# A two-layer diffusion backbone: the mixer's products in another order, with the convolution's taps between the low halves of split weights

**Profile.** How to read it: one execution, slowest core, us unless ns; L and a number is a source line. 1 busy time by engine, 2 the same in 40 slices (tenths; PEclk the granted TensorE clock), 3 DMA queues, 4 the chain that set the end, 5 groups by cost and what they waited for, 6 DMA issues and landing times.

```text
span 2111.2 us, 23689 instructions
## 1 busy us (share of the span) xinstructions
PE 1916.6 (91%) x9110; PEld 1431.0 (68%) x9110; DVE 1405.7 (67%) x1431; ACT 1074.5 (51%) x1009; POOL 29.9 (1%) x53
## 2 busy tenths in 40 slices
PE   4999959869996999869689999999999999999995
PEld 1875444447884874444368888888888888888884
DVE  1446574334455446672458888888988889888896
ACT  2442221234442451221157777777777777777772
POOL 1000010000000000000000000000000000000000
PEclk8999979979998999979879999999999999999998
DMA  9565422445546555313349999999999999999991
GB/s 348 193 233 206 151 85 94 163 159 197 208 180 243 182 182 204 136 40 110 121 170 367 346 352 340 358 364 346 358 343 355 363 333 366 348 356 340 355 367 72
DMA packets 226989, 529.58 MB, mean 251 GB/s; under 512 B 4824, under 2 KB 7328, under 8 KB 226928
## 3 DMA queue, kind: packets, MB, share of 16 engines
q1 hardware_dynamic: 160256, 365.96, 48.0%
q10 hardware_dynamic: 63504, 152.97, 19.8%
q0 software_dynamic: 3168, 9.80, 1.5%
HBM read 526.10 MB, written 2.62 MB: 250 GB/s over the span
## 4 chain that ended last, share of the span: by engine, by line
PE 88%; DVE 6%; ACT 3%; issue 2%; DMA 1%; ACTq 0%; POOL 0%; DVEq 0%; SPq 0%; POOLq 0%
PE ps L813 19%; PE ps L815 19%; PE ps L814 19%; PE ps L746 15%; PE ps L767 2%; PE ps L770 2%; PE ps L769 2%; PE ps L803 2%; PE ps L1146 2%; PE ps L780 2%; DVE arena L1847 1%; PE ps L1174 1%; ACT arena L1267 1%; PE ps L1046 1%; DMA ring<-in_w_mod 1%
## 5 line engine op out<-in xcount | busy, mean ns | idle before, releaser
L2114 DVE TENSOR_TENSOR arena_r<-ring,arena_r 128x2048 fp32r<-128x2048 f32 x224 | 512.0, 2292 | 100.3 <-ACT arena_r L1562 95.5
L1562 ACT ACTIVATE arena_r<-ring 128x2048 fp32r<-128x2048 f32 x224 | 429.0, 1916 | 85.8 <-PE ps L815 85.8
L813 PE MATMUL ps<-arena_r 128*128 128x512 f32 x1128 | 447.4, 397 | 22.4 <-DVE arena_r L1622 14.1
L814 PE MATMUL ps<-arena_r 128*128 128x512 f32 x1128 | 440.6, 391 | 0.0
L815 PE MATMUL ps<-arena_r 128*128 128x512 f32 x1128 | 411.8, 391 | 0.0
L2114 DVE TENSOR_TENSOR ring_r<-ring,ring_r 128x2048 fp32r<-128x2048 f32 x112 | 256.6, 2291 | 42.7 <-ACT ring_r L1562 41.6
L813 PEld LDWEIGHTS ps<-arena_r 128*128 128x128 f32 x1128 | 213.7, 189 | 67.1 <-issue 23.2
L813 PE MATMUL ps<-ring_r,arena_r 128*128 128x512 f32 (+1 forms) x592 | 239.1, 404 | 20.7 <-DVE ring_r L1622 8.3
L815 PEld LDWEIGHTS ps<-arena_r 128*128 128x128 f32 x1128 | 213.3, 189 | 46.5
L814 PEld LDWEIGHTS ps<-arena_r 128*128 128x128 f32 x1128 | 213.5, 189 | 43.8
L1562 ACT ACTIVATE ring_r<-ring 128x2048 fp32r<-128x2048 f32 x112 | 214.7, 1917 | 45.4 <-PE ps L815 43.1
(11 more groups left out here) (237 smaller groups left out, 1940.6 us busy)
## 6 DMA issues: line engine op xcount, KB each, us to landing
ring<-in_moe_w_gate SPq DMA_DIRECT2D x56, 2048.0 KB, 7.7
ring<-in_moe_w_up ACTq DMA_DIRECT2D x48, 2048.0 KB, 7.7
ring<-in_moe_w_down SPq DMA_DIRECT2D x32, 2048.0 KB, 7.7
ring<-in_w_in SPq DMA_DIRECT2D x28, 2048.0 KB, 10.3
ring<-in_w_mod SPq DMA_DIRECT2D x24, 2048.0 KB, 8.2
ring<-in_moe_w_down ACTq DMA_DIRECT2D x24, 2048.0 KB, 7.8
ring<-in_moe_w_up SPq DMA_DIRECT2D x8, 2048.0 KB, 7.7
ring<-in_ffd_w_gate SPq DMA_DIRECT2D x5, 2048.0 KB, 9.9
```

Of the source, the lines that this page charges most:

```text
L813: mm(o_, hi, w_hi[:, n], start=start, stop=False)
L814: mm(o_, hi, w_lo[:, n], start=False, stop=False)
L1562: act_(e_part(j)[0], raw_part(j), ACT.Copy).then_inc(part_hi, 1)
L2114: V.tensor_tensor(w_lo, raw_part(j), w_hi.bitcast(F32), ALU.subtract).then_inc(part_lo, 1)
```

**Old kernel.**

| | before |
|---|---|
| median of 3 runs | 2114.42 us (2113.53 to 2116.68) |
| the profiled execution | 2113.33 us, span 2111.2 us |
| PE / weight loads / DVE / ACT busy | 1916.6 / 1431.0 / 1405.7 / 1074.5 us |
| PE busy, 0 to 52.8 us | 23.70 us, granted clock 0.87 |
| PE busy, 264 to 317 us | 29.32 us, granted clock 0.71 |
| PE busy, 897 to 950 us | 33.89 us, granted clock 0.75 |

**Task.**

```python
h = x * (1 + sc1) + sh1                       # mod = silu(cond) @ w_mod + b_mod
z = h @ w_in                                  # qa, ka, va, ra, gda, qb, kb, vb, cvi, mg
y_a = (rms(gla_bidir(qa, ka, va, gates)) * gla_norm * silu(ra)) @ w_br_gla
y_b = neighbourhood_or_context_attention(qb, kb, vb) @ w_br_na
y_c = silu(LN(depthwise_conv31(a * sigmoid(gt)))) @ w_br_cv
mix = (g0 * y_a + g1 * y_b + g2 * y_c) @ w_out    # g = sigmoid(mg)
x = LN(alpha * x + g1 * mix)
h = x * (1 + sc2) + sh2
x = LN(alpha * x + g2 * ffn(h))               # layer 0: dense SwiGLU; layer 1: top 2 of 8 experts
```

**Change tried.** The units of the convolution's inputs (cva, cvg) come ahead of vb and r. Of 31 taps per layer, one comes behind the low halves of vb, and 24 come in pairs behind the low halves of the parts of r, qk and kb; the last six stand in the first group's GLA and softmax. The context group's softmax gets its own buffers and runs inside GLA. Each modulation unit is cut into its row product (`mod_mm`) and its transposes (`mod_turn`), with other products between; each product for the merge gates is issued by group. The conditioning vectors are loaded in the layout in which they are used, the identity matrix by itself, and the other tables, vectors and x later.

```diff
-MSPLIT = ("v", "vb", "r", "cva", "cvg", "qk", "kb", "qb")
+MSPLIT = ("v", "cva", "cvg", "vb", "r", "qk", "kb", "qb")
...
             for i, name in enumerate(UNITS):
-                if i == 1:
-                    sp.wait_ge(vecs_in, 16 * 14)
+                if name == ("mod", 0, EARLY[-1]):
+                    sp.dma_start(x[:, 0:D], a["x_prompt"][0]).then_inc(x_in, 16)
+                    sp.dma_start(x[:, D:2 * D], a["x_sample"][0]).then_inc(x_in, 16)
+                if name == ("vb", 0):
+                    sp.dma_start(cst[:, P:], a["const_tables"][:, P:]).then_inc(consts_in, 16)
...
+            pe.wait_ge(ident_in, 16)
             for i in EARLY:
-                mod_unit(0, i, mrow)
+                mod_mm(0, i), mod_turn(0, i, mrow)
+                if i == 0:
+                    vectors()
...
-                mgate(0)
-                mod_unit(l, 8, mrow)
+                mgate(0, 0)
+                mod_turn(l, 7, mrow)
+                mgate(0, 1)
+                mgate(1, 0)
                 gla_scores(0)
-                mgate(1)
-                mod_unit(l, 9, mrow)
+                mod_mm(l, 8)
+                mgate(1, 1)
                 gla_states(0)
...
-                lo_unit("kb")
+                early_lo(DFIRST["vb", l] + 3)
+                conv_taps(0, 1)
+                tap = 1
+                for kind in ("r", "qk"):
+                    for j in range(4):
+                        early_lo(DFIRST[kind, l] + j)
+                        conv_taps(tap, tap + 2)
+                        tap += 2
                 await_product(dv, "gda", l)
                 free(V.tensor_copy(gdaT[0:32, :], bank(("gda", l))[0:32, 0:T]), "gda", l)
+                for j in range(4):
+                    early_lo(DFIRST["kb", l] + j)
+                    conv_taps(tap, tap + 2)
+                    tap += 2
...
-                gla_prepare(0)
-                conv_taps(0, 12)
+                gla_args(0)
+                conv_taps(tap, tap + 2)
+                gla_operands(0)
+                conv_taps(tap + 2, tap + 4)
                 gla_mask(0)
                 gla_carry(0)
+                softmax_args(0)
+                conv_taps(tap + 4, TAPS)
+                softmax_scale(0)
+                gla_result(0)
+                gla_args(1)
+                gla_squares(0)
                 gla_norm(0)
-                gla_prepare(1)
-                conv_taps(12, 22)
+                gla_operands(1)
                 gla_mask(1)
                 gla_carry(1)
+                gla_result(1)
+                gla_squares(1)
                 gla_norm(1)
-                conv_taps(22, TAPS)
+                conv_norm()
                 mod_columns(4, 10, 32)
...
-                conv_norm()
-                softmax(0)
-                softmax(1)
+                softmax_args(1)
+                softmax_scale(1)
```

More of the change, by code:

```diff
@@ L113, in mod, with modT @@
     def mod(l, i):
-        p("mod", l, i), p("modT", l, i)
+        p("mod", l, i)
         u(("mod", l, i), ("mod", l, i))
+    def modT(l, i):
+        p("modT", l, i)
     def w_token(l, name):
@@ L120, in w_token, with mg @@
         u((name, l), (name, l, G - 1))
-    def mg(l, n):
-        p("mg", l, 0, n), p("mg", l, 1, n)
-        u((MG[n], l), ("mg", l, 1, n))
+    def mg(l, n, g):
+        p("mg", l, g, n)
+        if g == G - 1:
+            u((MG[n], l), ("mg", l, 1, n))
     for i in EARLY:
-        mod(0, i)
+        mod(0, i), modT(0, i)
     for l in range(DEPTH):
         if l:
-            mod(l, 4)
+            modT(l, 3), mod(l, 4)
         for g in range(G):
@@ L133, in plan @@
             if l and g == 0:
-                mod(l, 5)
+                modT(l, 4), mod(l, 5), modT(l, 5)
             p("v", l, g)
         u(("v", l), ("v", l, 1))
-        w_token(l, "vb"), w_token(l, "r")
         for i in range(2):
@@ L144, in plan @@
             mod(l, 4)
+        w_token(l, "vb")
+        if l == 0:
+            modT(l, 4)
+        w_token(l, "r")
         p("gda", l), p("q", l), p("k", l)
@@ L149, in plan @@
         p("glog", l, 0), p("glog", l, 1)
+        if l == 0:
+            modT(l, 5)
         p("kb", l, 0), p("kb", l, 1), u(("kb", l), ("kb", l, 1))
+        mod(l, 6)
         p("rope", l)
-        mod(l, 6)
         p("cum", l, 0), p("cum", l, 1)
+        modT(l, 6)
         p("qb", l, 0), p("qb", l, 1), u(("qb", l), ("qb", l, 1))
         mod(l, 7)
-        mg(l, 0)
-        mod(l, 8)
-        p("keT", l, 0), p("att", l, 0, 0), p("att", l, 0, 1)
-        mg(l, 1)
+        mg(l, 0, 0)
+        modT(l, 7)
+        mg(l, 0, 1)
+        mg(l, 1, 0)
+        p("keT", l, 0), p("att", l, 0, 0), p("att", l, 0, 1)
+        mod(l, 8)
+        mg(l, 1, 1)
+        p("kv", l, 0, 0), p("kv", l, 0, 1)
+        p("sc", l, 0, 0), p("sc", l, 0, 1)
+        modT(l, 8)
+        mg(l, 2, 0)
+        p("o", l, 0)
+        mg(l, 2, 1)
+        p("PT", l, 0, 0), p("PT", l, 0, 1)
         mod(l, 9)
[L161 to L164, removed]
+        mg(l, 3, 0)
+        modT(l, 9)
         p("oT", l, 0)
-        mg(l, 4)
+        p("attT", l, 0)
+        mg(l, 3, 1)
         p("keT", l, 1), p("att", l, 1, 0), p("att", l, 1, 1)
-        mg(l, 5)
+        mg(l, 4, 0)
         p("kv", l, 1, 0), p("kv", l, 1, 1)
-        p("o", l, 1), p("oT", l, 1)
+        mg(l, 4, 1)
+        p("o", l, 1)
+        mg(l, 5, 0)
+        p("cvtok", l, 0), p("cvtok", l, 1)
+        p("oT", l, 1)
+        mg(l, 5, 1)
+        p("cvT", l, 0), p("cvT", l, 1)
         p("kbtok", l), p("kctxT", l), p("bias", l, 0), p("bias", l, 1)
[L172 to L175, removed]
         for i in range(4):
@@ L181, in plan @@
             u(("br", l, b), ("y", l, b, 1, 1))
-        p("attT", l, 0)
         for i in range(4):
             p("PT", l, 1, i)
+        mod(l, 10)
         p("attT", l, 1)
@@ L188, in plan @@
         u(("br", l, 1), ("y", l, 1, 1, 1))
+        modT(l, 10)
         for g in range(G):
             p("gbc", l, 0, g, 0), p("gbc", l, 0, g, 1)
-        mod(l, 10)
         for g in range(G):
             p("mT", l, g, 0), p("mT", l, g, 1)
+        mod(l, 11)
         for g in range(G):
             p("mix", l, g, 0), p("mix", l, g, 1)
+            if g == 0:
+                modT(l, 11)
         u(("out", l, 0), ("mix", l, 1, 0)), u(("out", l, 1), ("mix", l, 1, 1))
-        mod(l, 11)
         for g in range(G):
@@ L457, in build @@
         h_split = sem("h_split")
-        consts_in, x_in, vecs_in, wgda_in, gup_in = (sem(n) for n in ("consts_in", "x_in", "vecs_in", "wgda_in", "gup_in"))
+        consts_in, x_in, vecs_in, wgda_in, gup_in, ident_in, c_in = (
+            sem(n) for n in ("consts_in", "x_in", "vecs_in", "wgda_in", "gup_in", "ident_in", "c_in"))
         state_in, bias_in, ctx_in, vctx_in, ln_in, router_in = (
@@ L611, in _ @@
                     await_product(sp, *LAST[before])
-                if name[0] not in ("mod", "wg", "wu", "wd") and name[-1] == 1 and SLOT[i] == RING - 1:
+                if i >= UIDX["v", 1] and SLOT[i] == RING - 1:
                     await_product(sp, "Y", 1, 1)
@@ L784, in copied, with vectors, mod_mm @@
                 await_copied(pe, *name)
[L787 to L795, removed]
+            def vectors():
+                pe.wait_ge(vecs_in, 16 * 12)
+                o_ = claim("vecs")
+                tr(o_[:, 0:128], rows[:, 0:P], ident)
+                tr(o_[:, 128:252], rows[0:124, P:2 * P], ident[0:124, 0:124])
+                full(tr(o_[:, 252:376], rows[0:124, 2 * P:3 * P], ident[0:124, 0:124]), "vecs")
+            def mod_mm(l, i):
                 w = arrived(("mod", l, i))
@@ L827, in columns @@
                             ks = slice(k * T + g * P, k * T + (g + 1) * P)
+                            if kind == "v" and i == 0 and k == 0:
+                                pe.wait_ge(h_split, g + 1)
                             ins = split_mm([(outs_[g][:, 0:fn], slice(c * fn, (c + 1) * fn))], h_hi[:, ks], rest[:, ks],
@@ L833, in columns, with turned_x @@
                         ins.then_inc(part_used, 1)
+            def turned_x(l, g):
+                for h in range(2):
+                    turned(("hT", l, g, h), [x[:, g * D + (4 * h + j) * P:g * D + (4 * h + j + 1) * P] for j in range(4)])
+            pe.wait_ge(ident_in, 16)
             for i in EARLY:
-                mod_unit(0, i, mrow)
+                mod_mm(0, i), mod_turn(0, i, mrow)
+                if i == 0:
+                    vectors()
+                if i == EARLY[-2]:
+                    pe.wait_ge(x_in, 32)
+                    for g in range(G):
+                        turned_x(0, g)
             for l in range(DEPTH):
@@ L842, in _ @@
                 if l:
-                    mod_unit(l, 4, mrow2)
+                    mod_turn(l, 3, mrow2), mod_mm(l, 4)
                 for g in range(G):
-                    if l == 0:
-                        pe.wait_ge(x_in, 32)
-                    else:
+                    if l:
```

(232 more changed lines are left out.)

126 lines of the change are left out of this document (62 added, 64 removed).

**Forecast.** PE was taken to set the mixer's time, except at waits before transposes whose source DVE or ACT must still make. Gains of 30 + 7 + 6 + 6 = 49 us gave about 2065 us, range 2035 to 2095.

**Outcome.** New time over old: 0.9782, so faster.

| | before | changed |
|---|---|---|
| median | 2113.98 us (4 runs) | 2068.41 us (2066.65 to 2068.78, 4 runs) |
| ratio | 1 | 0.9782, 95% interval 0.9765 to 0.9799 |

The account below looks back on a forecast made before the run.

Parts of the forecast that it names:

- The 30 us for DVE waits: Late mixer stretch, both layers: four fifths of the 18.4 us of three DVE waits go, 30 us in all.
- three waits per layer: PE's waits for DVE in the mixer: 7.2 us last softmax, 6.7 us last convolution tap, 4.5 us second GLA norm.
- the wait of 7.2 us: First layer's mixer: PE waits 7.2 us before a transpose, taken to be for the last softmax.
- all 47.8 us of taps: Mixer: 120 tap instructions, 480 ns each, take 47.8 us of DVE between GLA and softmax while PE waits.
- The taps should hide: Split units: per part, DVE's low half and eight tap instructions take 5.1 us, under about 6.9 us of PE products.
- The rival, slower: Taps hold up low halves of r: 12 parts at 3.84 us, 46 us per layer, about 2157 us; chance 0.07.
- The small terms: Gains besides the DVE waits: 7 us copy waits, 6 us at the start, 6 us granted clock.
- At the start 6 us: Kernel start: first conditioning products ahead of PE's 15.1 us wait for small tables gain 6 us; weights must still come.
- For the copies of rows 7 us: Modulation units: products between a mod row and its transposes take 7 us off the copy waits in all.
- For the clock a gain of 6 us: Whole kernel: fewer PE pauses keep the granted clock up, for 6 us.

**Why the prediction was right, and which of its steps were not.**

The kernel went from 2113.98 to 2068.41 us, ratio 0.9782 (0.9765 to 0.9799); 2065 us was forecast. The direction and the main cause were right. That the total came within 4 us is luck: the gain of one stretch was forecast too small and a cost in the stretch ahead of it was put at nothing, and the two errors nearly cancel.

**Main cause.** The gain lies in the stretch of GLA, merge gates and scores. PE's stops there for DVE went away, and it shrank from 152.6 to 123.9 us in the first layer and from 151.7 to 123.9 us in the second: 56.5 us, more than the 45.6 us that the whole change brought, since 25.8 us went back in the stretch ahead of it, in which PE multiplies the split units. PE's idle time in the later stretch fell from 26.2 and 27.0 us to 2.4 us in each layer, 48 of the 56.5 us; the other 8 us are busy time of PE, saved at a higher clock. Its parts:
- The taps of the convolution are no longer last there, 26.2 us over both layers: with the taps alone put back as they had been, the stretch took 136.8 and 137.2 us, and PE waited 11.8 us in each layer for the last one. This is their share with the rest of the change in place: in the kernel before, its last nine taps moved forward alone took 14.2 us off this stretch, so the parts need not add up.
- The first group's softmax now runs inside GLA, about 9 us in this stretch: with it put back, the stretch took 128.6 and 128.3 us.
- The other 21 us or so were not taken apart on the chip. In the traces, PE's waits of 4.5 us for the GLA norm and of about 4 us for the convolution's norm (line 1860, shown below for the first layer), and those for copies of modulation rows, are gone in each layer. The granted clock, 0.90 and 0.91 of full speed before, is 0.99 after in both.

```profile
PE ps L780 <- DVE arena L1860: 4.1, 2, 2.7
```

**The 30 us for DVE waits: right in kind, too small.** The forecast took four fifths of three waits per layer. The stretch gave nearly twice that, since all three waits went, a fourth (the 4.1 us) and those for copies went with them, and PE kept its clock. The forecast also took the wait of 7.2 us for one for the last softmax. It was the context group's, the first of the two: PE's timeline before shows it ahead of eight transposes, and the second group's scores come only behind them:

```profile
310.57 1.97 PE L780 MATMUL ps<-cst,arena 128*128 128x128 f32 x8 [7.17 <-DVE arena L1890]
312.34 0.64 PE L1001 MATMUL ps<-arena 128*128 128x128 f32 x2
```

Nor do all 47.8 us of taps lie between GLA and the softmax, as the forecast had it. In DVE's timeline before, 36 instructions of nine taps do, 14.3 us, and the others stand inside GLA:

```profile
280.75 14.34 DVE L1847 SCALAR_TENSOR_TENSOR arena<-z,vecs,arena 128x256 f32<-128x256 f32 x36
```

**"The taps should hide": wrong, and the step that failed.** The forecast multiplied 24 products by their mean duration of 288 ns, got 6.9 us for PE's share of a part of a split unit, and set DVE's 5.1 us under it, so that taps between the low halves would cost nothing. But durations of products overlap. A product starts every 0.12 us, so a part takes PE 2.9 us, and DVE, with one low half and two taps, sets the pace at 4.30 us (not 5.1 us, since its instructions overlap too). The trace of the kernel before already showed how often products start:

```profile
105.79 0.28 PE L767 MATMUL ps<-arena_r 128*128 128x256 f32 x1
105.91 0.28 PE L769 MATMUL ps<-arena_r 128*128 128x256 f32 x1
106.03 0.28 PE L770 MATMUL ps<-arena_r 128*128 128x256 f32 x1
```

The cost is shown by two runs: with the taps out of the split units, those stretches shrank by 15.4 and 19.9 us (35.3 us together; 12 parts times the 1.4 us between 4.30 and 2.9 make 17 us a layer), and with one tap per part in place of two (2.72 us on DVE) they were as short as with none, 111.0 and 111.3 us. The Trainium skill, "TensorE: Matmul & The Clock Gate", section "Back-to-back issue gap", gives 262 cycles for 256 columns between isolated products, an estimate of 109 ns at 2.4 GHz; the 0.12 us of this trace is about a tenth longer.

PE's waits for the low halves, 2.8 us in the first layer, show only a part of this price. DVE runs ahead of PE at first, and later the same delay comes back as waits of 4.6 us for the gates of GLA and of 2.4 us for a modulation row, both absent with the taps put back, and as lost clock: the products of the unit qb behind those pauses took 13.4 us at a granted clock of 0.86 (11.7 us before, at 1.00).

**The rival, slower, came in part true.** The forecast's way to a slower time had the taps hold up the low halves of r, twelve parts at the full 3.84 us of a tap pair, 46 us per layer. They did hold them up, at 15.4 and 19.9 us, since PE works while DVE makes taps. In the first layer PE waited for no part of r, as DVE was still ahead, and then for two parts each of qk and kb (the first at 115.6 us); in the second layer the waits begin in r (at 700.3 us).

**So the taps' place cost more than it gave.** Between the low halves it cost 35.3 us and took 26.2 us off the later stretch. With the taps put back as they had been and all else as changed, the kernel took 2061.82 us (ratio 0.9740, 0.9724 to 0.9756, against 0.9782); with all 31 in DVE's idle time of the GLA stretch and none last, 2035.10 us (0.9613, 0.9597 to 0.9629), and that stretch stayed at 123.9 us. The rest of the change earns the gain; its best-known part is that DVE is done with its results by the time PE comes to transpose them.

**The small terms.** At the start 6 us were forecast: the first split product came 4.3 us earlier. PE's wait for the small tables fell from 15.1 to 3.9 us, but the wait for weights of the modulation grew from 3.3 to 11.5 us. For the copies of rows 7 us were forecast in all. PE's waits for ACT's copies from PSUM before transposes and scores fell from 25.1 to 13.1 us over the first 1200 us, 12 us. For the clock a gain of 6 us was forecast; its worth in time was not separated. It rose in the GLA stretches (0.90 and 0.91 to 0.99) but fell in the split stretches (0.97 in both to 0.93 and 0.92).

**What to carry to other kernels.**

Price a stage of PE by the distance between the starts of its products in the timeline, never by count times mean duration; then set what another engine does per part against that. Work of an off-path engine did best here where that engine stood idle while PE had independent products, and what counted was that none of it came last before PE needed the result. When a change has several parts, undo the one in its name alone: here it cost more than it brought, and the rest carried the gain.

**What the runs showed of the hardware.**

DVE's instructions overlap a little too: in the changed kernel tap instructions are 0.475 us long by the trace and start every 0.396 us, so eight take 3.25 us and not 3.8 us. And the pauses ahead of the unit qb cost PE twice. In the changed kernel PE was busy for 7.0 us of the 14.0 us ahead of that unit, and the granted clock was 0.77 in them and still 0.86 in the unit itself, where PE did not pause. These are averages of two levels, 1.00 (2.4 GHz) and 0.50 (1.2 GHz): the clock was at 0.50 from 148.9 to 159.1 us, 3.8 us into the unit, and at 1.00 behind that (windows of the changed kernel):

```profile
141.30:155.30 14.00, 6.98 (x45) 5.01 (x45) 9.11 (x11) 11.69 (x15) 0.00 (x0) 0.77 0.67 241
155.30:168.70 13.40, 13.40 (x102) 13.27 (x104) 3.28 (x7) 0.86 (x3) 0.00 (x0) 0.86 0.47 158
```

With no tap in the split stretch the same unit ran at 1.00, in 11.8 us.
